# The first modulation tile on TensorE in a decoder layer on one core: w_ada's first tile with rows on partitions, x's last square on VectorE

## The chip, the cores and the metric

The kernel runs on one core of a Trainium2 chip, as one program on its five engines: TensorE (PE, matrix products into PSUM; PEld are its weight loads), VectorE (DVE), ScalarE (ACT), GpSimd (POOL) and SyncE (SP), whose queue issues nearly all DMA transfers. Each engine works through its own instruction list in order, and the engines meet at semaphores. The metric is the device time of one execution in microseconds; lower is better.

## What is computed

One layer over 512 tokens of 1024 features, in float32. A conditioning vector c gives, through silu and the matrix w_ada, a shift, a scale and a gate. x is normalised, modulated by scale and shift, and multiplied by w_in. Its eight column groups feed block-sparse attention and a short gated convolution, whose results are normalised, gated, joined, multiplied by w_out and added to x.

```python
mod = jax.nn.silu(c) @ w_ada + b_ada
shift, scale, gate = jnp.split(mod, 3, axis=-1)
h = rmsnorm(x, g_norm) * (1.0 + scale[:, None, :]) + shift[:, None, :]
proj = h @ w_in
q, k, v, z_attn, b_g, c_g, h_c, z_conv = jnp.split(proj, splits, axis=-1)
...
y = jnp.concatenate([y_attn, y_conv], axis=-1) @ w_out
x = x + gate[:, None, :] * y
return rmsnorm(x, g_final)
```

## The kernel before

Features are cut into 8 tiles of 128 (KT), tokens into 4 tiles of 128 (TT). Every float32 product of the layer is made of three fast ones, with each operand split into a high part (rounded) and a low part (the rest): high by low, low by high, high by high.

The **head phase** treats the 8 feature tiles one after the other, as chunks 0 to 7. For chunk j, TensorE (head_chunk) multiplies h's tile j with 896 columns of w_in: the four token tiles of v, and 128 columns each of q, k and the convolution's C, seven products of 512 columns, each in three terms, 21 matmuls. They add up in seven PSUM banks over all chunks. After the head phase come 25 "units" of 24 matmuls, the attention's scores and values, and the output projection.

For each chunk the other engines make the operands:
- VectorE (mod_half) multiplies a tile of w_ada, laid out with the output features on partitions and the 1024 inputs along the row, by silu(c) copied to all partitions (c_bc), and sums along the row: once for scale (into acc), once for shift (into sh). ScalarE makes gs from acc (1 + scale, times g_norm, with b1 holding the constant part).
- ScalarE makes h's high part h_hi and the whole h32 from x's columns with gs and sh; VectorE makes the low part h_lo. The weights are split likewise into w_hi (ScalarE, for chunk 0 POOL) and w_lo (VectorE).
- For chunks 0 and 1, x's columns come from x itself: x is loaded by token tiles (xt), its squares are summed on ScalarE (square_x), POOL takes the power -1/2 (rstd), VectorE scales the first three tiles (scale_x) and ScalarE the last one (scale_last_x, 128 columns at a time), and TensorE transposes them into PSUM (x_turned; bank 0 for chunk 0, bank 7 for chunk 1). Later chunks load transposed columns and multiply them by `rows`, rstd turned into a row by TensorE and copied from PSUM by VectorE.

The order of everything is written out by hand per engine. On TensorE, ahead of chunk 0, stand eight transposes that spread silu(c), two matmuls of zeros (keep_warm, of 512 and 256 columns), the transposes of x's tiles with those of the sine and cosine tables between them (x_tiles, table), one more keep_warm, rstd's transposes, the last x tile, and a last keep_warm. Chunk 0 starts when the first half of its h_hi is there. SP issues x's four tiles, w_ada's first tile in two halves (ada0), w_in's first rows in two parts, then the next tiles in turn.

Of the kernel before, what the change touches and what calls it, by code (L numbers as in the profile page):

```python
# [7 lines left out]
ALU = mybir.AluOpType  # L8
# [37 lines left out]
def build(nc, x, xcols_d, prm_d, ada0_d, ada_d, whead_d, wslots_d, gfin_d, out):  # L46
# [27 lines left out]
    with ExitStack() as ctx:  # L74
# [119 lines left out]
        x_sq, x_rstd, x_norm, x_norm3, x_tr, x1_ok = sem("x_sq"), sem("x_rstd"), sem("x_norm"), sem("x_norm3"), sem("x_tr"), sem("x1_ok")  # L194
# [82 lines left out]
        def _(sp):  # L277
# [14 lines left out]
            for m in range(TT):  # L292
                sp.dma_start(xt[:, m, :], x[m * P:(m + 1) * P, :]).then_inc(x_in[m], 16)
            for two in range(2):
                sp.dma_start(ada[0][:, two, :], ada0_d[two]).then_inc(a01_in[two], 16)
# [89 lines left out]
        def _(act):  # L385
# [37 lines left out]
            square_x(1)  # L423
            copy_c_half(0)
            copy_c_half(1)
            square_x(2)
# [4 lines left out]
            square_x(3)  # L431
            def scale_last_x(lo, hi):

                nc.scalar.activation(xt[:, TT - 1, lo:hi], xt[:, TT - 1, lo:hi], ACT.Copy, scale=rstd[:, TT - 1:TT]
                                     ).then_inc(x_norm3, 1)

# [4 lines left out]
            act.wait_ge(x_rstd, TT)  # L441
            scale_last_x(0, P)
            for j in range(KT):
                act.wait_ge(mod_step, 2 * j + 1)

                nc.scalar.activation(gs[:, j:j + 1], acc[:, j:j + 1], ACT.Identity, scale=prm[:, C_GN + j:C_GN + j + 1],
                                     bias=b1[:, j:j + 1]).then_inc(mod_ok, 1)
                if j:
                    head_w(j)
# [13 lines left out]
                if j == 0:  # L463
                    half = S // 2
                    nc.scalar.activation(h_hi[:, j, 0:half], bank(0, 0, half), ACT.Identity, scale=gs[:, j:j + 1],
                                         bias=sh[:, j:j + 1]).then_inc(hhi_half, 1)
                    nc.scalar.activation(h_hi[:, j, half:], bank(0, half), ACT.Identity, scale=gs[:, j:j + 1],
                                         bias=sh[:, j:j + 1]).then_inc(hhi_ok, 1)
                else:
# [4 lines left out]
                if j == 0:  # L474
                    scale_last_x(P, XW)
# [208 lines left out]
        def _(pool):  # L684
# [10 lines left out]
            for m in range(TT):  # L695
                pool.wait_ge(x_sq, m + 1)
                nc.gpsimd.tensor_scalar(ssx_e[:, m:m + 1], ssx[:, m:m + 1], EPS, None, ALU.add).then_inc(pool_step, 1)
                pool.wait_ge(pool_step, 4 + m)
# [81 lines left out]
        def _(dve):  # L780
# [28 lines left out]
            def mod_half(j, two):  # L809
                if j < 2:  # L810
                    src = ada[j]
                    dve.wait_ge(a01_in[2 * j + two], 16)
                    if j == 0:
# [373 lines left out]
        def _(pe):  # L1187
# [15 lines left out]
            def keep_warm(w):  # L1203

                nc.tensor.matmul(bank(6, 0, w), ident[:, :], mask[:, 0:w], start=True, stop=True)

            keep_warm(BANK)
            keep_warm(2 * P)

# [10 lines left out]
            def x_tiles():  # L1220
                for m in range(TT - 1):
                    if m == 2:
                        table(0)
                        table(1)
# [3 lines left out]
                keep_warm(2 * P)  # L1228

                pe.wait_ge(x_rstd, TT)  # L1230
# [4 lines left out]
                pe.wait_ge(x_norm3, 1)  # L1235
                x_turned(0, TT - 1).then_inc(x_tr, 1)
# [14 lines left out]
            def head_chunk(j):  # L1251
                operands = list(head_operands(j))
                if j == 0:

# [3 lines left out]
                    pe.wait_ge(hhi_half, 1)  # L1258
# [245 lines left out]
```

## Time and profile before

| | us |
|---|---|
| median of 3 runs | 258.96 |
| lowest, highest run | 258.91, 259.29 |
| the profiled execution: its own time | 259.06 |
| its span in the profile | 257.3 |
| TensorE busy | 245.9 (96% of the span) |
| VectorE busy | 212.5 (83%) |
| ScalarE busy | 139.6 (54%) |
| GpSimd busy | 132.6 (52%) |

The span runs from the first recorded instruction to the last; the execution's own time has 1.8 us more around it. In a timeline row the first number is the start, the second the time from the start to the end of the group; matmuls are pipelined, so that starts tell their pace and durations contain a latency.

### The profile page before, as it was taken

Reading aid. Unit: us, or ns where it says so; the run is one execution under the profiler, and the core shown is the slowest. Engines: PE = TensorE matmul, PEld = TensorE weight load, DVE = VectorE, ACT = ScalarE, POOL = GpSimd, SP = SyncE. Lnnn points to the kernel's source line nnn. Section 1 sums busy time; section 2 is a strip of 40 time slices with the busy share of each in tenths; the row PEclk is TensorE's granted clock in tenths of the full one; section 3 lists DMA queues with packets and bytes.
Section 4 is the critical chain, followed back from the end, with each engine's and each line's share of the span. In section 5 each row is a group of like instructions: output and inputs, shape, how many; then the busy total and the mean of one; then the engine's idle time right before and its main releaser. Section 6 shows DMA issues by size and latency. Waiting matters only on the chain.

```text
span 257.3 us, 3570 instructions
## 1 busy us (share of the span) xinstructions
PE 245.9 (96%) x1184; PEld 203.1 (79%) x1184; DVE 212.5 (83%) x344; ACT 139.6 (54%) x233; POOL 132.6 (52%) x104
## 2 busy tenths in 40 slices
PE   2999999999999999999999999999999999999991
PEld 2668888888888888788888888888888888888881
DVE  2899999799499975997999699964599879798455
ACT  4975566555278560495553584268693564011342
POOL 2510000396716554527199675927659395792440
PEclk9999999999999999999999999999999999999999
DMA  6999996599714784095944438385226892200034
GB/s 252 397 418 428 412 426 231 201 340 304 232 45 119 247 245 164 5 354 169 294 147 142 137 105 257 94 262 151 92 50 165 319 418 81 82 3 0 41 124 163
DMA packets 18689, 52.20 MB, mean 203 GB/s; under 512 B 3696, under 2 KB 7920, under 8 KB 17392
## 3 DMA queue, kind: packets, MB, share of 16 engines
q1 hardware_dynamic: 18384, 51.67, 57.7%
q10 hardware_dynamic: 288, 0.32, 0.4%
q8 instruction: 9, 0.15, 0.2%
q14 instruction: 8, 0.07, 0.1%
HBM read 40.43 MB, written 2.10 MB: 165 GB/s over the span
## 4 chain that ended last, share of the span: by engine, by line
PE 92%; ACT 2%; DMA 2%; issue 1%; POOL 1%; DVE 0%; POOLq 0%; DVEq 0%; ACTq 0%
PE ps L1189 23%; PE ps L1191 23%; PE ps L1190 23%; PE ps L1271 5%; PE ps L1341 3%; PE ps L1288 2%; PE ps L1294 2%; PE ps L1357 2%; PE ps L1350 2%; PE ps L1292 2%; PE ps L1286 2%; ACT x_junk L394 2%; DMA prm<-in_prm 2%; PE ps L1281 1%; PE ps L1280 1%
## 5 line engine op out<-in xcount | busy, mean ns | idle before, releaser
L716 POOL TENSOR_TENSOR w_lo<-raw,w_hi 128x512 fp32r<-128x512 f32 x58 | 89.4, 1568 | 85.4 <-ACT w_hi L416 50.3
L1189 PE MATMUL ps<-h_lo,w_hi 128*128 128x512 f32 x201 | 78.8, 392 | 0.0
L1191 PE MATMUL ps<-h_hi,w_hi 128*128 128x512 f32 x201 | 78.3, 390 | 0.0
L1190 PE MATMUL ps<-h_hi,w_lo 128*128 128x512 f32 x201 | 78.2, 389 | 0.0
L1189 PEld LDWEIGHTS ps<-h_lo,w_hi 128*128 128x128 f32 x201 | 37.7, 188 | 8.1
L1191 PEld LDWEIGHTS ps<-h_hi,w_hi 128*128 128x128 f32 x201 | 37.7, 188 | 8.1
L1190 PEld LDWEIGHTS ps<-h_hi,w_lo 128*128 128x128 f32 x201 | 37.7, 188 | 7.6
L416 ACT ACTIVATE w_hi<-raw 128x1024 fp32r<-128x1024 f32 x29 | 30.3, 1051 | 6.5 <-DMA raw<-in_wslots 6.5
L517 ACT ACTIVATE probs<-probs,rmin 128x384 f32<-128x384 f32 (+3 forms) x32 | 17.6, 550 | 14.0 <-DVE rmin L963 14.0
L963 DVE CUSTOM_DVE_ANT_0 probs<-mask,ps 128x384 f32<-128x384 f32 (+3 forms) x32 | 13.4, 482 | 7.0 <-PE ps L1341 7.0
L523 ACT ACTIVATE pt_hi<-pt_raw 128x1280 fp32r<-128x1280 f32 x8 | 10.2, 1273 | 10.7 <-DMA pt_raw<-probs 10.7
L723 POOL TENSOR_TENSOR sqsum<-sqsum,sq 128x512 f32<-128x512 f32 x6 | 9.8, 1627 | 8.6 <-ACT sq L540 8.6
L835 DVE CUSTOM_DVE_ANT_0 mod_junk<-ada,c_bc,prm 128x1024 f32<-128x1024 f32 x8 | 13.9, 1734 | 0.2
L656 ACT ACTIVATE sq_junk<-x 128x512 f32<-128x512 f32 (+1 forms) x8 | 4.8, 606 | 16.8 <-DVE x L1130 16.7
L980 DVE TENSOR_TENSOR pt_lo<-pt_raw,pt_hi 128x1280 fp32r<-128x1280 f32 x8 | 13.3, 1666 | 0.4 <-ACT pt_hi L523 0.4
L973 DVE TENSOR_TENSOR probs<-probs,ps 128x384 f32<-128x384 f32 (+3 forms) x32 | 13.4, 480 | 0.3
L716 POOL TENSOR_TENSOR wa_lo<-raw,wa_hi 128x512 fp32r<-128x512 f32 x8 | 13.2, 1670 | 0.5 <-ACT wa_hi L416 0.5
L1190 PE MATMUL ps<-wa_hi,ya_lo 128*128 128x512 f32 (+1 forms) x36 | 13.2, 365 | 0.0
L1191 PE MATMUL ps<-wa_hi,ya_hi 128*128 128x512 f32 (+1 forms) x36 | 13.2, 365 | 0.0
L1189 PE MATMUL ps<-wa_lo,ya_hi 128*128 128x512 f32 (+1 forms) x36 | 13.2, 365 | 0.0
L1189 PE MATMUL ps<-w_lo,yc_hi 128*128 128x512 f32 x32 | 12.5, 390 | 0.0
L1191 PE MATMUL ps<-w_hi,yc_hi 128*128 128x512 f32 x32 | 12.5, 390 | 0.0
(159 smaller groups left out, 473.1 us busy)
## 6 DMA issues: line engine op xcount, KB each, us to landing
raw<-in_wslots SPq DMA_DIRECT2D x33, 512.0 KB, 4.3
ada<-in_ada SPq DMA_DIRECT2D x10, 1024.0 KB, 11.3
pt_raw<-probs SPq DMA_DIRECT2D x32, 160.0 KB, 3.0
raw<-in_whead SPq DMA_DIRECT2D x7, 448.0 KB, 9.2
xt<-in_x SPq DMA_DIRECT2D x4, 512.0 KB, 5.0
ada<-in_ada SPq DMA_DIRECT2D x4, 512.0 KB, 8.1
qd<-qt SPq DMA_DIRECT2D x16, 128.0 KB, 3.6
kd<-kt SPq DMA_DIRECT2D x16, 128.0 KB, 2.9
```

Of the source, the lines that this page charges most:

```text
L416: nc.scalar.activation(slot_place(n)[0], src[:, :], ACT.Copy).then_inc(s_hi, 1)
L517: nc.scalar.activation(token_row(i, h), token_row(i, h), ACT.Exp, scale=-1.0, bias=rmin[:, e:e + 1], accum_out=psums[:, e:e + 1]).then_inc ...
L523: nc.scalar.activation(pt_hi[h][:, :], pt_raw[h][:, :], ACT.Copy).then_inc(p_hi, 1)
L716: ins = nc.gpsimd.tensor_tensor(lo[:, half], src[:, half], hi[:, half].bitcast(F32), ALU.subtract)
L835: dve.tensor_tensor_reduce(junk[:, :], src[:, two, :], c_bc[:, :], 1.0, first, ALU.mult, ALU.add, to).then_inc(mod_step, 1)
L963: dve.tensor_tensor_reduce(token_row(i, h), behind, score, 1.0, 3.0e38, ALU.add, ALU.min, rmin[:, e:e + 1]).then_inc(row_min, 1)
L973: ins = nc.vector.tensor_tensor(token_row(i, h), token_row(i, h), each, ALU.mult)
L980: nc.vector.tensor_tensor(pt_lo[h][:, :], pt_raw[h][:, :], pt_hi[h][:, :].bitcast(F32), ALU.subtract).then_inc(p_lo, 1)
L1189: nc.tensor.matmul(o, a_hi, b_lo, start=start, stop=False)
L1190: nc.tensor.matmul(o, a_lo, b_hi, start=False, stop=False)
L1191: return nc.tensor.matmul(o, a_hi, b_hi, start=False, stop=stop)
L1271: nc.tensor.matmul(o, a_hi, b_hi, start=(j == 0), stop=False)
```

## The change

The first tile of w_ada, for chunk 0, is laid out on the host with input features on partitions. TensorE multiplies it by silu(c) as a column (csilu), 128x128 by 128x1, and adds eight such products for scale (bank 6) and eight for shift (bank 4): first_tile, once for each half of the inputs. VectorE then makes gs and sh of chunk 0 from these two columns. The tile's first half is loaded ahead of x's last tile. VectorE instead of ScalarE squares and scales the last x tile, and the constant is added in the sum rather than by POOL. On TensorE the tables come behind the first three x tiles, first_tile's halves stand ahead of the x tiles and ahead of the last one, both transposes of the last x tile follow each other, and one keep_warm is gone. The copy of `rows` moves to ScalarE. Chunk 1's h_hi is made in two halves as chunk 0's is, and both chunks' orders of products change.

```diff
+            sp.dma_start(ada[0][:, 0, :], ada0_d[0]).then_inc(a01_in[0], 16)
+            sp.dma_start(xt[:, TT - 1, :], x[(TT - 1) * P:TT * P, :]).then_inc(x_in[TT - 1], 16)
+            sp.dma_start(ada[0][:, 1, :], ada0_d[1]).then_inc(a01_in[1], 16)
...
-                        sp.wait_ge(x_sq, TT)
+                        sp.wait_ge(x_sq, TT - 1)
+                        sp.wait_ge(x_sum, 1)
...
             square_x(0)
             square_x(1)
+            square_x(2)
             copy_c_half(0)
-            copy_c_half(1)
-            square_x(2)
...
-            square_x(3)
...
+            copy_c_half(1)
...
-            act.wait_ge(x_rstd, TT)
-            scale_last_x(0, P)
...
-                if j == 0:
+                if j < 2:
...
+                    if j == 0:
+                        act.wait_ge(rows_tr, 1)
+                        nc.scalar.activation(rows[:, :], bank(1), ACT.Copy).then_inc(rows_ok, 1)
...
-                    scale_last_x(P, XW)
...
-            scale_x(0)
-            scale_x(1)
-            scale_x(2)
-            mod_half(0, 0)
-            mod_half(0, 1)
-            dve.wait_ge(rows_tr, 1)
-            nc.vector.tensor_copy(rows[:, :], bank(1)).then_inc(rows_ok, 1)
+            for m in range(TT - 1):
+                scale_x(m)
+            m = TT - 1
+            dve.wait_ge(x_in[m], 16)
+            dve.tensor_tensor_reduce(crow[:, :], xt[:, m, :], xt[:, m, :], 1.0 / D, EPS, ALU.mult, ALU.add,
+                                     ssx_e[:, m:m + 1]).then_inc(x_sum, 1)
+            scale_x(m)
+            dve.wait_ge(first_sums, 1)
+            nc.vector.scalar_tensor_tensor(out=gs[:, 0:1], in0=bank(6, 0, 1), scalar=prm[:, C_GN:C_GN + 1], in1=b1[:, 0:1],
+                                           op0=ALU.mult, op1=ALU.add).then_inc(mod_ok, 1)
+            nc.vector.tensor_tensor(sh[:, 0:1], bank(4, 0, 1), prm[:, C_B:C_B + 1], ALU.add).then_inc(mod_step, 2)
...
+            def first_tile(half):
+                pe.wait_ge(a01_in[half], 16)
+                for k in range(KT // 2):
+                    kt = half * KT // 2 + k
+                    for b, lo in ((6, 0), (4, P)):
+                        lo += 2 * P * k
+                        ins = nc.tensor.matmul(bank(b, 0, 1), ada[0][:, half, lo:lo + P], csilu[:, kt:kt + 1],
+                                               start=(kt == 0), stop=(kt == KT - 1))
+                if half:
+                    ins.then_inc(first_sums, 1)
+
+            pe.wait_ge(cb_ok, 1)
+            first_tile(0)
...
                 for m in range(TT - 1):
-                    if m == 2:
-                        table(0)
-                        table(1)
                     pe.wait_ge(x_norm, m + 1)
                     x_turned(0, m)
                     x_turned(1, m)
-                keep_warm(2 * P)
-
-                pe.wait_ge(x_rstd, TT)
+                table(0)
+                table(1)
+                first_tile(1)
+                pe.wait_ge(x_norm, TT)
+                x_turned(0, TT - 1).then_inc(x_tr, 1)
+                x_turned(1, TT - 1).then_inc(x_tr, 1)
...
-                    order = (2, 3, 4, 5, 0, 1)
+                    order = (2, 3, 4, 5, 1, 0)
                 else:
                     pe.wait_ge(hw_hi, j)
-                    pe.wait_ge(hhi_ok, j + 1)
-                    order = (0, 5, 6, 3, 4, 1, 2)
+                    order = (2, 3, 4, 5, 0, 6, 1) if j == 1 else (0, 5, 6, 3, 4, 1, 2)
+                pe.wait_ge(*((hhi_half, j + 1) if j < 2 else (hhi_ok, j + 1)))
...
+            pe.wait_ge(cb_ok, 2)
+            keep_warm(5, 2 * P)
```

TensorE's list between the first matmuls of zeros and chunk 0. In a row stand the line, the output, the moving operand and the stationary one (in `ps<-csilu,ada` the 128x1 column moves and w_ada's tile is loaded), and the semaphores waited for. Before:

```order
L1205 MATMUL ps<-mask,ident 128x256
L1218 MATMUL ps<-ident,xt 128x128 [waits x_norm]
L1218 MATMUL ps<-ident,xt 128x128
L1218 MATMUL ps<-ident,xt 128x128 [waits x_norm]
L1218 MATMUL ps<-ident,xt 128x128
L1214 MATMUL ps<-ident,sin_k 128x128 [waits trig_k]
```

and the same stretch of the changed kernel:

```order
L1208 MATMUL ps<-mask,ident 128x256
L1219 MATMUL ps<-csilu,ada_109 128x1 [waits a01_in0,cb_ok]
L1219 MATMUL ps<-csilu,ada_109 128x1 x7
L1235 MATMUL ps<-ident,xt 128x128 [waits x_norm]
L1235 MATMUL ps<-ident,xt 128x128
```

Eight one-column matmuls stand ahead of the first transposes of x. Further down TensorE's list, up to the first matmul of chunk 0, before:

```order
L1218 MATMUL ps<-ident,xt 128x128 [waits x_norm]
L1218 MATMUL ps<-ident,xt 128x128
L1205 MATMUL ps<-mask,ident 128x256
L1232 MATMUL ps<-ident,rstd 128x128 [waits x_rstd]
L1232 MATMUL ps<-ident,rstd 128x128 x3
L1218 MATMUL ps<-ident,xt 128x128 [waits x_norm3]
L1205 MATMUL ps<-mask,ident 128x256
L1271 MATMUL ps<-w_hi_53,h_hi 128x512 [waits cb_ok,hhi_half,trig_ok,hw_hi0]
```

and now, from the second table on:

```order
L1231 MATMUL ps<-ident,cos_k 128x128 [waits trig_k]
L1231 MATMUL ps<-ident,cos_k 128x128 x3
L1219 MATMUL ps<-csilu,ada_109 128x1 [waits a01_in1]
L1219 MATMUL ps<-csilu,ada_109 128x1 x7
L1235 MATMUL ps<-ident,xt 128x128 [waits x_norm]
L1235 MATMUL ps<-ident,xt 128x128
L1249 MATMUL ps<-ident,rstd 128x128 x4
L1208 MATMUL ps<-mask,ident 128x256 [waits cb_ok]
L1286 MATMUL ps<-w_hi_53,h_hi 128x512 [waits cb_ok,hhi_half,trig_ok,hw_hi0]
```

The second eight one-column matmuls stand between the tables and the last x tile, and rstd's transposes behind both of that tile's. On VectorE, from the scaling of the first x tiles to the low part of chunk 0's weights (ISA rows are the product with a sum, and its read-out), before:

```order
L840 TENSOR_SCALAR xt<-xt,rstd 128x256 [waits x_rstd] x3
L835 ISA mod_junk,acc<-ada_109,c_bc 128x1024 [waits cb_ok,a01_in0]
L835 ISA acc 128x1
L835 ISA crow,sh<-ada_109,c_bc,prm 128x1024 [waits mod_step,cb_ok,a01_in1]
L835 ISA sh 128x1
L848 COPY rows<-ps 128x512 [waits rows_tr]
L862 TENSOR_TENSOR w_lo_59<-raw_65,w_hi_53 128x896 [waits hw_hi0]
```

and now:

```order
L839 TENSOR_SCALAR xt<-xt,rstd 128x256 [waits x_rstd] x3
L845 ISA crow,ssx_e<-xt 128x1024 [waits x_in3]
L845 ISA ssx_e 128x1
L839 TENSOR_SCALAR xt<-xt,rstd 128x256 [waits x_rstd]
L849 SCALAR_TENSOR_TENSOR gs<-ps,prm,b_129 128x1 [waits first_sums]
L851 TENSOR_TENSOR sh<-ps,prm 128x1
L865 TENSOR_TENSOR w_lo_59<-raw_65,w_hi_53 128x896 [waits hw_hi0]
```

One product with a sum is left of two, over x instead of w_ada, and the two one-column operations that follow wait for TensorE.

## Rows read from the trace of the kernel before

**Rows 1.** The page: granted clock in 40 slices; engines' shares of the last chain.

```profile
PEclk9999999999999999999999999999999999999999
...
PE 92%; ACT 2%; DMA 2%; issue 1%; POOL 1%; DVE 0%; POOLq 0%; DVEq 0%; ACTq 0%
```

**Rows 2.** Busy us of PE, PEld, DVE, ACT, POOL; then clock, DMA, GB/s.

```profile
24.00:251.00 227.00, 227.00 (x1103) 188.87 (x1102) 191.90 (x300) 121.08 (x200) 125.49 (x84) 1.00 0.55 186
```

**Rows 3.** Timeline at chunk 0's start: start, us, engine, line, operation, idle before.

```profile
13.01 0.28 PE L1218 MATMUL ps<-ident,xt 128*128 128x128 f32 x1
...
13.40 0.56 ACT L465 ACTIVATE h_hi<-ps,sh,gs 128x256 fp32r<-128x256 f32 x1 [0.22 <-PE ps L1218]
...
14.11 0.47 PE L1271 MATMUL ps<-w_hi,h_hi 128*128 128x512 f32 x1 [0.39 <-ACT h_hi L465]
...
14.15 1.09 DVE L862 TENSOR_TENSOR w_lo<-raw,w_hi 128x896 fp32r<-128x896 f32 x1 [0.26 <-POOL w_hi L709]
```

**Rows 4.** Timeline: first matmuls of chunks 1 and 2; VectorE's first products of two chunks.

```profile
19.24 0.47 PE L1271 MATMUL ps<-h_hi,w_hi 128*128 128x512 f32 x1
...
24.09 0.39 PE L1271 MATMUL ps<-h_hi,w_hi 128*128 128x512 f32 x1
...
25.27 1.22 DVE L835 CUSTOM_DVE_ANT_0 mod_junk<-ada,c_bc 128x1024 f32<-128x1024 f32 x1
...
30.02 1.22 DVE L835 CUSTOM_DVE_ANT_0 mod_junk<-ada,c_bc 128x1024 f32<-128x1024 f32 x1
```

**Rows 5.** Timeline of VectorE: two small operations, then chunk 0's two products.

```profile
4.72 0.17 DVE L792 SCALAR_TENSOR_TENSOR b<-prm 128x8 f32<-128x8 f32 x1 [3.87 <-DMA prm<-in_prm]
...
4.81 0.16 DVE L794 CAST posf<-prm 128x4 f32<-128x4 int32 x1
...
10.51 1.22 DVE L835 CUSTOM_DVE_ANT_0 mod_junk<-ada,c_bc 128x1024 f32<-128x1024 f32 x1
...
11.91 1.28 DVE L835 CUSTOM_DVE_ANT_0 crow<-ada,c_bc,prm 128x1024 f32<-128x1024 f32 x1 [0.17 <-DVE acc L835]
```

**Rows 6.** Timeline: ScalarE's last square, POOL's power, a scaling, a bank's copy.

```profile
10.16 1.05 ACT L394 ACTIVATE x_junk<-xt 128x1024 f32<-128x1024 f32 x1
...
11.89 0.57 POOL L699 TENSOR_TENSOR rstd<-ssx_e,nhalf 128x1 f32<-128x1 f32 x1
...
12.50 0.40 ACT L434 ACTIVATE xt<-xt,rstd 128x128 f32<-128x128 f32 x1
...
15.88 0.60 ACT L477 ACTIVATE xt<-ps 128x512 f32<-128x512 f32 x1 [0.50 <-PE ps L1218]
```

**Rows 7.** SP's issue; two DMA issues, last number us to landing.

```profile
2.58 1.09 SPq L295 DMA_DIRECT2D ada<-in_ada  x2
...
xt<-in_x SPq DMA_DIRECT2D x1, 512.0 KB, 6.2
...
ada<-in_ada SPq DMA_DIRECT2D x1, 512.0 KB, 6.9
```

**Rows 8.** Weight loads of keep_warm (busy us, mean ns); timeline of TensorE's transposes.

```profile
L1205 PEld LDWEIGHTS ps<-mask,ident 128*128 128x128 f32 x8 | 1.8, 264 | 1.0 <-issue 1.0
...
9.37 1.06 PE L1218 MATMUL ps<-ident,xt 128*128 128x128 f32 x4
...
10.22 0.73 PE L1214 MATMUL ps<-ident,sin_k 128*128 128x128 f32 x4
...
10.79 0.60 PE L1214 MATMUL ps<-ident,cos_k 128*128 128x128 f32 x4
...
11.22 0.38 PE L1218 MATMUL ps<-ident,xt 128*128 128x128 f32 x2
```

**Rows 9.** Groups by shape: weight loads of 128 and of 64 columns, mean ns.

```profile
L1350 PEld LDWEIGHTS ps<-pt_hi,v 128*128 128x128 f32 x40 | 6.3, 188 | 0.6
...
L1357 PEld LDWEIGHTS ps<-pt_lo,v 128*64 128x64 f32 x16 | 1.6, 136 | 0.0
```

**Rows 10.** Timeline: weight loads around the scores' 128-column matmuls.

```profile
69.93 0.19 PEld L1341 LDWEIGHTS ps<-kd,qd 64*128 64x128 f32 x2
...
70.04 0.19 PEld L1341 LDWEIGHTS ps<-kd,qd 64*128 64x128 f32 x2
```

More of the change, by code:

```diff
@@ L193, in build @@
         c_silu, cb_out, cb_ok = sem("c_silu"), sem("cb_out"), sem("cb_ok")
-        x_sq, x_rstd, x_norm, x_norm3, x_tr, x1_ok = sem("x_sq"), sem("x_rstd"), sem("x_norm"), sem("x_norm3"), sem("x_tr"), sem("x1_ok")
+        x_sq, x_sum, x_rstd, x_norm, x_tr, x1_ok = sem("x_sq"), sem("x_sum"), sem("x_rstd"), sem("x_norm"), sem("x_tr"), sem("x1_ok")
+        first_sums = sem("first_sums")
         angle, trig_k, trig_tr, trig_ok = sem("angle"), sem("trig_k"), sem("trig_tr"), sem("trig_ok")
@@ L462, in _ @@
                     act.wait_ge(hlo_ok, j - 1)
-                if j == 0:
+                if j < 2:
                     half = S // 2
-                    nc.scalar.activation(h_hi[:, j, 0:half], bank(0, 0, half), ACT.Identity, scale=gs[:, j:j + 1],
+                    nc.scalar.activation(h_hi[:, j, 0:half], xs[:, 0:half], ACT.Identity, scale=gs[:, j:j + 1],
                                          bias=sh[:, j:j + 1]).then_inc(hhi_half, 1)
-                    nc.scalar.activation(h_hi[:, j, half:], bank(0, half), ACT.Identity, scale=gs[:, j:j + 1],
+                    nc.scalar.activation(h_hi[:, j, half:], xs[:, half:], ACT.Identity, scale=gs[:, j:j + 1],
                                          bias=sh[:, j:j + 1]).then_inc(hhi_ok, 1)
+                    if j == 0:
+                        act.wait_ge(rows_tr, 1)
+                        nc.scalar.activation(rows[:, :], bank(1), ACT.Copy).then_inc(rows_ok, 1)
                 else:
@@ L695, in _ @@
             for m in range(TT):
-                pool.wait_ge(x_sq, m + 1)
-                nc.gpsimd.tensor_scalar(ssx_e[:, m:m + 1], ssx[:, m:m + 1], EPS, None, ALU.add).then_inc(pool_step, 1)
-                pool.wait_ge(pool_step, 4 + m)
+                if m < TT - 1:
+                    pool.wait_ge(x_sq, m + 1)
+                    nc.gpsimd.tensor_scalar(ssx_e[:, m:m + 1], ssx[:, m:m + 1], EPS, None, ALU.add).then_inc(pool_step, 1)
+                    pool.wait_ge(pool_step, 4 + m)
+                else:
+                    pool.wait_ge(x_sum, 1)
                 nc.gpsimd.tensor_tensor(rstd[:, m:m + 1], ssx_e[:, m:m + 1], nhalf[:, 0:1], ALU.pow
@@ L812, in mod_half @@
                     dve.wait_ge(a01_in[2 * j + two], 16)
-                    if j == 0:
+                    if two == 0:
                         dve.wait_ge(cb_ok, 2)
@@ L840, in scale_x @@
                 nc.vector.tensor_scalar(xt[:, m, 0:XW], xt[:, m, 0:XW], rstd[:, m:m + 1], None, ALU.mult).then_inc(x_norm, 1)
-            scale_x(0)
-            scale_x(1)
-            scale_x(2)
-            mod_half(0, 0)
-            mod_half(0, 1)
-            dve.wait_ge(rows_tr, 1)
-            nc.vector.tensor_copy(rows[:, :], bank(1)).then_inc(rows_ok, 1)
+            for m in range(TT - 1):
+                scale_x(m)
[8 more added lines that the diff above has]
+            nc.vector.tensor_tensor(sh[:, 0:1], bank(4, 0, 1), prm[:, C_B:C_B + 1], ALU.add).then_inc(mod_step, 2)
             def scale_columns(j):
@@ L1201, in _, with keep_warm @@
             pe.wait_ge(mask_ok, 1)
-            def keep_warm(w):
-                nc.tensor.matmul(bank(6, 0, w), ident[:, :], mask[:, 0:w], start=True, stop=True)
-            keep_warm(BANK)
-            keep_warm(2 * P)
+            def keep_warm(b, w):
+                nc.tensor.matmul(bank(b, 0, w), ident[:, :], mask[:, 0:w], start=True, stop=True)
+            keep_warm(6, BANK)
+            keep_warm(6, 2 * P)
+            def first_tile(half):
[10 more added lines that the diff above has]
+            first_tile(0)
             def table(n):
@@ L1253, in head_chunk @@
                 if j == 0:
+                    operands.pop()
                     pe.wait_ge(hw_hi0, 1)
@@ L1302, in _ @@
             x_tiles()
-            keep_warm(2 * P)
+            pe.wait_ge(cb_ok, 2)
+            keep_warm(5, 2 * P)
             for j in range(KT):
@@ L1463, in host_layout @@
             ada[j, :, two] = w_ada[:, of].T
+    ada0 = np.stack([w_ada[:, D:D + P], w_ada[:, 0:P]], axis=1).reshape(2, 4, P, 2 * P).transpose(0, 2, 1, 3).reshape(2, P, D)
     head = np.concatenate([np.arange(start["V"], start["V"] + A), cols("Q0"), cols("K0"), cols("C0")])
@@ L1482, in host_layout @@
     xcols = v["x"][0, :, 256:].T.reshape(6, P, 512).transpose(1, 0, 2)
-    return [("x", v["x"][0]), ("xcols", xcols), ("prm", prm), ("ada0", ada[0].transpose(1, 0, 2)),
+    return [("x", v["x"][0]), ("xcols", xcols), ("prm", prm), ("ada0", ada0),
             ("ada", ada[1:]), ("whead", whead), ("wslots", np.ascontiguousarray(np.stack(slots))),
```

27 lines of the change are left out of this document (7 added, 20 removed).

## The prediction

> **What bounds the kernel now.** I read the totals first, then the waits of TensorE in time, then the microseconds before its first real matmul. TensorE carries 92% of the chain that ended last [rows 1]. Between 24 and 251 us it is busy 227.00 of 227.00 us [rows 2]: there is no gap in which a delay could be absorbed, so the time is the moment at which the head phase starts, plus a fixed amount of matmul work. The head phase's chunks begin on TensorE at 14.11, 19.24 and 24.09 us [rows 3, 4]. The second chunk takes 4.85 us; the first took 5.13, so 0.28 more, for small waits and one transpose in its middle. VectorE keeps the same pace: its first product of a chunk starts at 25.27 and at 30.02, 4.75 us apart [rows 4]. So whatever starts the first chunk later must delay VectorE's row too, or the other engine sets the pace; I follow both.
>
> What opens the first chunk: the fourth x tile is transposed at 13.01, ScalarE makes the first half of h from 13.40, and TensorE starts 0.71 us after that, at 14.11 [rows 3]. TensorE is not the limit there: it stands idle for 0.39 us before that matmul, for ScalarE [rows 3].
>
> **What the change takes off that path.** VectorE loses two products of 1.22 and 1.28 us [rows 5] and the copy of rows; ScalarE loses the last square (1.05) and two scalings of 0.40 [rows 6]; POOL loses one small add. VectorE gains a square of the last x tile, which I price as the product it resembles, 1.28, one more scaling, 0.40 as on ScalarE, and two operations on one column, which I price by the two small ones that follow each other at 4.72 and 4.81, 0.25 us for both [rows 5]. ScalarE gains the copy of rows, priced by its copy of a bank, 0.60 [rows 6].
>
> The last x tile now comes one place later in the queue. The fifth load is issued at 2.58 and lands 6.9 us later [rows 7], so x's last tile arrives at 9.5; the fourth was issued before 2.58 and lands after 6.2 [rows 7], so the first half of w_ada's tile is there by 8.8. VectorE squares from about 9.8 to 11.1; POOL's power (0.57 [rows 6]) ends at 11.7; the scaling ends at 12.1. The transpose of that tile, at 13.01 now [rows 3], could then start 0.8 us earlier. If nothing else stood in the way the gain would be about that.
>
> **What it puts on TensorE.** first_tile issues 8 matmuls of one column for each half, 16 in all, between the transposes. Each float32 matmul appears in the trace as two: the four calls of keep_warm left 8 weight loads [rows 8]. So there are 16 pairs of weight load and matmul in each half, 32 in all, and every one loads a new 128x128 piece of w_ada. With one column to stream, the load is not hidden behind anything. Its price is the unknown of this case. No row shows a one-column matmul. The nearest ones:
> - A load of 128 columns takes 188 ns, of 64 columns 136 [rows 9]. The difference, 52 ns for 64 columns, makes 104 ns for 128, and the rest is a latency that can overlap.
> - In the scores, the six 128-column matmuls have nothing wide to hide behind: the loads of successive pairs start at 69.93 and 70.04 [rows 10], 0.11 us apart, though 128 columns stream in half of that. They use half the rows each, two at once.
> I take **0.11 us a pass**. The lower bound is 0.055, if the two loads of such a pair went one after the other; the upper is 0.19, the whole load, if nothing of it overlaps.
>
> TensorE's speed matters as well. Four transposes take 0.85 us from 9.37 to 10.22, and 0.43 from 10.79 to 11.22 [rows 8]: a factor of two, as between the clock's two levels of 1.2 and 2.4 GHz, although the page shows a granted clock of nine tenths or more in every slice [rows 1]. The rate doubles at about 10.5. Before that a pass costs 0.21.
>
> Now the queue, from 9.37, when keep_warm is through (unchanged). The first half's tile is there (8.8), and c's first half, which ScalarE copies right after the third square, is done by then too.
> - first_tile(0): 5 passes at 0.21 up to 10.5, then 11 at 0.11: ends 11.63.
> - 6 transposes of x and 8 of the tables at 0.11: 1.54, to 13.17. Their inputs are ready, since the same transposes ran by 11.3 before [rows 8].
> - first_tile(1): 16 passes, 1.76, to 14.93. Its tile, one place behind x's, has long landed.
> - The transposes of x's last tile stand behind it, though their input has been ready since 12.1. That is the price of the order.
> - VectorE waits for the sums, then makes gs and sh: 0.15 + 0.25, to 15.35. Behind this wait stand the low part of the weights and chunk 1's products.
> - ScalarE's h from 15.4 (the transpose, 0.39 before it as now, is ready at 15.3), first head matmul 0.71 later: **16.1**, against 14.11. That is 2.0 us late.
>
> The first chunk then loses its transpose and most of its waits: 4.85 instead of 5.13, to 20.95 against 19.24, so 1.7 late. Check of VectorE: the low weights start at 15.4 instead of 14.15 [rows 3], 1.25 late. h_lo(0) then has to wait for h32, which on ScalarE now stands behind both halves of h (to 16.5) and the copy of rows (0.60, to 17.1), where before it followed the halves at once; some 0.5 of these are not covered by the product of 1.22 in between. That makes VectorE 1.7 to 1.8 late, and from there it keeps its 4.75 a chunk against TensorE's 4.85: both agree. The second chunk's h in halves (0.56 for a half [rows 3]) buys nothing, since its first half is there at about 20.4, before 20.95. The wait on SP for the new sum costs nothing: in its queue it stands behind the wait for the low weights of chunk 0, which end near 16.5, and the sum is there at 11.1. The loads behind it move by some 1.3 us, like their readers. The keep_warm that is gone is not in the count.
>
> **Sum.** 2.0 for the start, less 0.28 recovered in the first chunk: +1.7 on the profiled execution's 259.06 (span 257.3), which gives 260.8. That execution lies 0.1 over the median of the runs, 258.96, so I predict **260.7**. My range for this case is 260.0 to 261.4.
>
> **Rivals.**
> (a) The pass is cheap, so not slower. What speaks for it: the two half-row loads of [rows 10] may have followed each other, 0.055 each. What speaks against it: the 52 ns per 64 columns of [rows 9]. At 0.055 (0.11 before 10.5), the first half ends at 10.8, the transposes at 12.34, the second half at 13.22, h starts at 13.65 and the head at 14.4: 0.3 late, all recovered in the first chunk, 259.0. At 0.03 the second half ends at 12.45, the head starts at 13.6, and the time is 258.1. So 0.055 is the point from which the sign turns. The Trainium skill ("TensorE: Matmul & The Clock Gate", Back-to-back issue gap) puts matmuls of 1 to 64 columns at some 25 ns from start to start; that section says itself that it leaves the weight loads out. By its figure alone the estimate would be 258.1, and no row here shows such a spacing.
> (b) The slow rate lasts longer. Where full matmuls and transposes ran from 9.37 on, there are now one-column passes, and of the two later keep_warm one is gone. If the rate rises only near 14 us, the first half ends at 12.7, six transposes at 14.0, the tables at 14.9, the second half at 16.65 and the head starts at 17.85: 262.5. If it rises only with the head, 32 passes and 14 transposes at 0.21 put it at 20.2, and the time is about 266. For it: nothing in the trace has run like this. Against it: TensorE's work up to 9.37 is unchanged, and the passes leave no long rest.
> (c) The pass costs a whole load, 0.19 (0.34 before 10.5): first half to 12.9, second to 17.4, head at 18.6, 263.2.
>
> **How the numbers follow.** I give the forecast 0.58, (a) 0.27 (of it 0.14 near 259.0 and 0.13 below), (b) 0.10, (c) 0.05. Within 0.2% is 258.44 to 259.48, about what a measurement of this kernel can tell from no change. So faster 0.13, same 0.14, slower 0.73. The range from 258.5 to 263.2 leaves out the faster part (0.13) and the larger half of (b), 0.07.
>
> **What the profile after would show.** 32 records of one-column matmuls (16 + 16) starting 0.11 us apart, 0.21 before about 10.5; VectorE idle before gs, released by TensorE; the transposes of x's last tile long after its scaling; the first head matmul near 16.1, the second chunk near 21.0, the third near 25.8, and no waits of TensorE after that. A spacing near 0.03 to 0.05 with a head start before 14.1 would prove me wrong, as would x's tile or h as the last thing waited for instead of the sums.

## The result, and the profile after

The changed kernel took 260.5 us in the median of six runs, against 259.1 for the kernel before beside it: a ratio of 1.0046 [1.0033, 1.0058], slower by about 1.2 us. Forecast were 260.7 and a loss of 1.7; sign and mechanism came as forecast, the size came out smaller, by a fifth (the profiled execution's 1.37) to three tenths (1.2). Two of the six executions took 266.9 and 267.3, near the 266 that rival (b) gives if the rate rises only with the head, and are left out of the ratio; no profile of one exists. The profiled execution took 260.43 (span 258.6), 1.37 more than the one of before (259.06).

From the page after, the chain that ended last, as in [rows 1]:

```profile
PE 95%; DMA 2%; issue 1%; DVE 0%; POOL 0%; POOLq 0%; DVEq 0%; ACT 0%
```

Busy time of the changed kernel's engines between 24 and 251 us (PE, PEld, DVE, ACT, POOL; then granted clock, DMA, GB/s), as in [rows 2]:

```profile
24.00:251.00 227.00, 227.00 (x1098) 188.50 (x1097) 191.71 (x298) 121.50 (x199) 123.52 (x83) 1.00 0.56 185
```

TensorE's share of the chain has grown from 92% to 95%, and the body is as full as before: 227.00 of 227.00 us. So the loss lies ahead of it. TensorE's timeline after, from the first one-column passes to the starts of three chunks (start, us, line, operation, shape, count):

```profile
9.29 2.15 PE L1219 MATMUL ps<-csilu,ada 128*128 128x1 f32 x16
11.30 0.85 PE L1235 MATMUL ps<-ident,xt 128*128 128x128 f32 x6
11.98 0.60 PE L1231 MATMUL ps<-ident,sin_k 128*128 128x128 f32 x4
12.42 0.60 PE L1231 MATMUL ps<-ident,cos_k 128*128 128x128 f32 x4
12.86 1.84 PE L1219 MATMUL ps<-csilu,ada 128*128 128x1 f32 x16
14.56 0.41 PE L1235 MATMUL ps<-ident,xt 128*128 128x128 f32 x2
...
15.82 1.17 PE L1286 MATMUL ps<-w_hi,h_hi 128*128 128x512 f32 x4
...
20.71 1.07 PE L1286 MATMUL ps<-w_hi,h_hi 128*128 128x512 f32 x4
...
25.47 0.39 PE L1286 MATMUL ps<-h_hi,w_hi 128*128 128x512 f32 x1
```

The passes are there, 16 and 16. The second sixteen take 1.70 us from 12.86 to the next group's start at 14.56. The three chunks start at 15.82, 20.71 and 25.47, against 14.11, 19.24 and 24.09 [rows 3, 4]: 1.71, 1.47 and 1.38 late. By the third chunk the delay is the whole difference of the two executions, 1.37.

The other engines' timeline after, from the scaling of x's first three tiles to h:

```profile
8.79 1.03 DVE L839 TENSOR_SCALAR xt<-xt,rstd 128x256 f32<-128x256 f32 x3
9.74 1.22 DVE L845 CUSTOM_DVE_ANT_0 crow<-xt 128x1024 f32<-128x1024 f32 x1
...
11.04 0.55 POOL L698 TENSOR_TENSOR rstd<-ssx_e,nhalf 128x1 f32<-128x1 f32 x1 [1.61 <-DVE ssx_e L845]
11.55 1.12 POOL L708 CAST w_hi<-raw 128x512 fp32r<-128x512 f32 x2
11.62 0.68 DVE L839 TENSOR_SCALAR xt<-xt,rstd 128x256 f32<-128x256 f32 x1 [0.66 <-POOL rstd L698]
...
14.74 0.22 DVE L849 SCALAR_TENSOR_TENSOR gs<-ps,prm,b 128x1 f32<-128x1 f32 x1 [2.44 <-PE ps L1219]
14.87 0.15 DVE L851 TENSOR_TENSOR sh<-ps,prm 128x1 f32<-128x1 f32 x1
...
15.11 0.56 ACT L459 ACTIVATE h_hi<-ps,sh,gs 128x256 fp32r<-128x256 f32 x1 [1.31 <-DVE sh L851]
```

Here the reader sees which operand is last. x's last tile is scaled by 12.30 (11.62 + 0.68) and its transposes run only at 14.56, behind the passes. VectorE then stands idle for 2.44 us, released by TensorE's sums, and ScalarE's h for 1.31, released by sh. The wait that the change removed, ScalarE for the transpose of x [rows 3], has become a wait of two engines for TensorE.

Single passes in TensorE's timeline after, from narrow windows (a record lasts longer than its spacing, so starts are compared):

```profile
9.36 0.35 PE L1219 MATMUL ps<-csilu,ada 128*128 128x1 f32 x1
9.58 0.35 PE L1219 MATMUL ps<-csilu,ada 128*128 128x1 f32 x1
9.79 0.30 PE L1219 MATMUL ps<-csilu,ada 128*128 128x1 f32 x1
9.96 0.36 PE L1219 MATMUL ps<-csilu,ada 128*128 128x1 f32 x2
10.07 0.36 PE L1219 MATMUL ps<-csilu,ada 128*128 128x1 f32 x2
```

The starts lie 0.22 and 0.21 us apart up to 9.8 and 0.11 from 9.96 on. The rate doubles near 9.9, not near 10.5 as in the kernel before.

### The profile page after: what moved, and what is told of

It is laid out like the page before. It is cut to its first block, busy times and chain, and to the rows that moved or that the text cites. A ratio compares the mean times of both kernels' runs of the same rounds, so it can differ in the third digit from the quotient of the medians.

```text
span 258.6 us, 3624 instructions
## 1 busy us (share of the span) xinstructions
PE 248.2 (96%) x1214; PEld 206.5 (80%) x1214; DVE 211.4 (82%) x344; ACT 138.4 (54%) x230; POOL 130.6 (51%) x103
## 4 chain that ended last, share of the span: by engine, by line
PE 95%; DMA 2%; issue 1%; DVE 0%; POOL 0%; POOLq 0%; DVEq 0%; ACT 0%
PE ps L1192 23%; PE ps L1194 23%; PE ps L1193 23%; PE ps L1286 5%; PE ps L1353 3%; PE ps L1299 2%; PE ps L1305 2%; PE ps L1369 2%; PE ps L1362 2%; PE ps L1297 2%; PE ps L1303 2%; DMA prm<-in_prm 2%; PE ps L1219 1%; PE ps L1208 1%; PE ps L1200 1%
## 5 line engine op out<-in xcount | busy, mean ns | idle before, releaser
L715 POOL TENSOR_TENSOR w_lo<-raw,w_hi 128x512 fp32r<-128x512 f32 x58 | 88.3, 1548 | 90.1 <-ACT w_hi L419 52.2
L834 DVE CUSTOM_DVE_ANT_0 mod_junk<-ada,c_bc,prm 128x1024 f32<-128x1024 f32 x8 | 14.5, 1810 | 0.2
L652 ACT ACTIVATE sq_junk<-x 128x512 f32<-128x512 f32 (+1 forms) x8 | 4.8, 606 | 16.1 <-DVE x L1133 15.9
L983 DVE TENSOR_TENSOR pt_lo<-pt_raw,pt_hi 128x1280 fp32r<-128x1280 f32 x8 | 12.2, 1529 | 0.7 <-ACT pt_hi L519 0.4
```

The costliest lines, as they stand in the source:

```text
L715: ins = nc.gpsimd.tensor_tensor(lo[:, half], src[:, half], hi[:, half].bitcast(F32), ALU.subtract)
L834: dve.tensor_tensor_reduce(junk[:, :], src[:, two, :], c_bc[:, :], 1.0, first, ALU.mult, ALU.add, to).then_inc(mod_step, 1)
L983: nc.vector.tensor_tensor(pt_lo[h][:, :], pt_raw[h][:, :], pt_hi[h][:, :].bitcast(F32), ALU.subtract).then_inc(p_lo, 1)
```

## Experiments

My theory: the head phase starts when the 32 passes are through, each pass costs 0.11 us (0.21 at the lower rate), and every microsecond of that start is a microsecond of the result. Its rivals were that a pass is cheap and something else is late, that the lower rate is the cost, and that chunk 1's halves or the load order matter. The load order and the new orders of products had no run of their own. In the profile after, neither the passes nor the square of x's last tile shows idle time for a load (their lines above). "Zeros" below are matmuls of zeros by keep_warm.

**The lower rate taken away.** Zeros start at about 2.2 us, before the transposes of silu(c), and last longer ahead of the passes:

```diff
             pe.wait_ge(ident_ok, 1)
+            pe.wait_ge(mask_ok, 1)
+            keep_warm(6, BANK)
+            keep_warm(6, 2 * P)
+            keep_warm(6, P)
             pe.wait_ge(c_silu, 1)
...
             keep_warm(6, BANK)
-            keep_warm(6, 2 * P)
+            keep_warm(6, BANK)
```

> The changed kernel with TensorE working on zeros from about 2.1 us on, before silu(c) is there (512, 256 and 128 columns), and two of 512 columns ahead of the first passes. Theory: the rate doubles well before the passes, all 32 of them take 0.11 us, the first half starts at about 8.9 (when c's first copy is done) instead of 9.29 and ends near 10.7 instead of 11.19: 0.5 us earlier, 259.8, with no execution near 267. Rival: the rate falls back during the passes, since they hardly stream anything, and the time is 260.3 or more, with executions near 267 as before.

Measured 259.99 (259.81 to 260.76), ratio 1.003 [1.0017, 1.0043]: as expected. TensorE's timeline of this kernel:

```profile
8.95 1.95 PE L1223 MATMUL ps<-csilu,ada 128*128 128x1 f32 x16
...
12.32 1.84 PE L1223 MATMUL ps<-csilu,ada 128*128 128x1 f32 x16
14.02 0.41 PE L1239 MATMUL ps<-ident,xt 128*128 128x128 f32 x2
...
15.28 1.16 PE L1290 MATMUL ps<-w_hi,h_hi 128*128 128x512 f32 x4
...
20.16 1.07 PE L1290 MATMUL ps<-w_hi,h_hi 128*128 128x512 f32 x4
```

The first sixteen now take 1.80 us to the next group's start (2.01 after) and begin 0.34 earlier; the head begins 0.54 earlier, and the profiled execution took 259.96, 0.47 less. What stays of the loss, 0.9 us, isn't the lower rate. The same zeros in the kernel before serve as the control:

> The kernel before, with TensorE working on zeros from 2 us on: the control for the other three. Theory: chunk 0 of the kernel before waits for VectorE's shift and the last x tile, not for TensorE's queue, so the rate before 10.5 us does not count: 258.9 to 259.2. Rival: the earlier high rate is a gain of its own, 0.4 us or more, and what it brought the changed kernel says nothing on the passes.

Measured 259.17 (258.99 to 260.31), 1.0008 [0.9994, 1.0022], with the head at 14.11 as before: the zeros by themselves change nothing there. The profiled execution took 260.25, and most of what it lost lies far behind the head. There TensorE waits once for VectorE (engine, line, what it waited for; us in total, times, longest):

```profile
PE ps L1189 <- DVE m L895: 0.4, 1, 0.4
```

That matmul starts at 169.85. In the kernel before it starts at 169.28 and waits for nothing, and 7 us further on the delay is 0.93. So there is a scatter of about 1 us that has nothing to do with the head's start.

**The lower rate brought back.** Both early keep_warm are taken out of the changed kernel.

```diff
-            keep_warm(6, BANK)
-            keep_warm(6, 2 * P)
```

> The changed kernel without the two matmuls of zeros ahead of the first passes. Theory: TensorE's rate stays at the low of its two levels through passes and transposes, 0.21 us each, until the full matmuls of the head phase have run for some time: the first pass starts near 8.9, the 32 passes and 14 transposes take about 10 us, chunk 0 starts near 20, and the time is 265 to 268. Rival: weight loads and one-column matmuls raise the rate as full matmuls do: the first half starts 0.4 us earlier at the low rate and the time is within 0.7 us of 260.3.

Measured 263.35, 266.6 and 267.79 (a fourth execution took 1422.41): slower, two of the three in the size expected. TensorE's timeline of the profiled execution, at 263.35 the shortest of them:

```profile
9.00 3.54 PE L1217 MATMUL ps<-csilu,ada 128*128 128x1 f32 x16 [2.02 <-ACT c_bc L423]
12.41 1.52 PE L1233 MATMUL ps<-ident,xt 128*128 128x128 f32 x6
...
15.43 2.12 PE L1217 MATMUL ps<-csilu,ada 128*128 128x1 f32 x16
...
18.66 1.17 PE L1284 MATMUL ps<-w_hi,h_hi 128*128 128x512 f32 x4
```

After 2.02 us of idle time the first sixteen take 3.41 to the next group, 0.213 each, and the transposes behind them run at half speed too; the rate rises only within the second sixteen. The head starts 2.84 later than after, and the execution took 2.92 more. So rival (b) of the prediction is a real mechanism, and without the two early keep_warm it came. With them it stayed away in the profiled execution of the changed kernel, but the next run shows that they don't always hold it off.

**The passes halved.** The second half's matmuls are left out, and with them half of each sum.

```diff
-                for k in range(KT // 2):
+                for k in range(0 if half else KT // 2):
...
-                if half:
+                if not half:
                     ins.then_inc(first_sums, 1)
```

> The changed kernel without the second half of its one-column matmuls, so 16 passes instead of 32 (half of the terms of chunk 0's scale and shift are left out). Theory: the passes stand in TensorE's queue on the path that opens chunk 0. Sixteen passes of 0.11 us gone are 1.78 us: the last x tile is transposed at about 12.9 instead of 14.56, chunk 0 starts near 14.0 instead of 15.82, and the time falls from 260.3 to about 258.5. Rival: the passes lie beside the x path or VectorE's work, which would have been as late without them: the time stays within 0.4 us of 260.3.

Measured 259.6 (258.76 to 262.98), 1.0032 [1.0003, 1.006], between theory and rival, and too scattered to decide. TensorE's timeline of the profiled execution (262.98):

```profile
9.25 3.41 PE L1219 MATMUL ps<-csilu,ada 128*128 128x1 f32 x16
12.52 1.52 PE L1235 MATMUL ps<-ident,xt 128*128 128x128 f32 x6
...
17.25 1.28 PE L1286 MATMUL ps<-w_hi,h_hi 128*128 128x512 f32 x4
```

Both early keep_warm are in place, and the rate is low all the same: the sixteen passes take 3.27 us, 0.20 each, and even with half of them the head starts at 17.25. The spans of two more executions are as long (260.3 and 260.4, against 260.0 here and 256.7 to 257.8 of the other seven). So the same edit on top of the zeros:

> The 16-pass version once more, now with TensorE working on zeros from 2 us on, so that its rate is the high one in every run (again half of the terms of chunk 0's scale and shift are left out). To be compared with the 32 passes under the same zeros: 259.99, chunk 0 at 15.28. Theory: 16 passes of 0.11 us gone move the transposes of the last x tile from 14.02 to about 12.3, chunk 0 starts near 13.5 and the time falls by 1.5 to 1.8 us, to about 258.3. Rival: VectorE's or the x path is nearly as late and takes back most of it: 259.2 or more.

Measured 259.23, 0.9994 [0.9981, 1.0006], in two groups, four executions at 258.4 to 258.7 and six at 259.2 to 259.6. Four of the six are longer only outside the span that the profiler records. By the span, eight of the ten lie at 256.5 to 256.8 and two at 257.6 and 257.7; with 32 passes under the same zeros the median is 258.1. So in the eight, sixteen passes less make 1.4 us less. The profiled execution (259.58, span 257.7) is one of the two long ones. Its TensorE timeline, then its windows (columns as in [rows 2]):

```profile
11.82 1.02 PE L1235 MATMUL ps<-ident,cos_k 128*128 128x128 f32 x4
...
14.40 1.68 PE L1290 MATMUL ps<-w_hi,h_hi 128*128 128x512 f32 x4
```

```profile
12.00:14.80 2.80, 2.80 (x13) 2.61 (x13) 2.59 (x5) 2.62 (x6) 0.64 (x2) 0.50 1.01 352
```

The granted clock falls to 0.50, the lower of the two levels (1.2 GHz), after sixteen passes and ten transposes. From 8.88 on TensorE is busy all the while; just ahead of the passes it had been idle for 0.95 us. The second table takes 1.02 instead of 0.60, and the whole run-up is stretched. To tell whether passes and transposes alone let the rate fall, one matmul of zeros (256 columns) stands behind the passes:

```diff
             first_tile(0)
+            keep_warm(1, 2 * P)
```

> The 16-pass version with zeros from 2 us on, and one matmul of zeros of 256 columns more behind the passes (half of the terms of chunk 0's scale and shift are left out). Its executions without it lay in two groups, 258.4 to 258.7 and 259.2 to 259.6, and the profiled one of the second shows the low rate from about 12 to 14.8 us. Theory: passes and transposes alone do not hold the high rate; with 0.43 us of zeros among them it holds, chunk 0 starts near 13.8, and all executions lie within 258.4 to 258.9. Rival: zeros of that length change nothing, and the second group is still there, 0.4 us later.

Measured 258.99 (258.86 to 259.34), 0.9999 [0.999, 1.0008]: one group, with spans of 257.0 to 257.4. That fits the cause but doesn't show it: two long spans in ten can stay away by chance, and the idle time ahead of the passes was only 0.20 us in this profile. The size was 0.3 off. The timeline of this kernel shows why:

```profile
13.12 0.59 ACT L437 ACTIVATE cos_t<-ps 128x512 f32<-128x512 f32 x1
...
13.59 0.57 ACT L459 ACTIVATE h_hi<-ps,sh,gs 128x256 fp32r<-128x256 f32 x1
...
14.30 0.47 PE L1291 MATMUL ps<-w_hi,h_hi 128*128 128x512 f32 x1 [0.28 <-ACT h_hi L459]
```

h has its sums (12.49) and its transpose (12.77) early, and stands behind ScalarE's copy of the cosine table. With sixteen passes the sums are no longer the last thing. The tables are, which the added zeros put some 0.5 us later, and the head starts at 14.30, 0.19 behind the kernel before.

**Sixteen passes more.** On top of the zeros, sixteen passes into a column that nobody reads.

```diff
                 if half:
+                    pe.wait_ge(cb_ok, 2)
+                    for lo in range(0, D, P):
+                        ins = nc.tensor.matmul(bank(5, 0, 1), ada[0][:, half, lo:lo + P], csilu[:, 0:1],
+                                               start=True, stop=True)
                     ins.then_inc(first_sums, 1)
```

> The changed kernel with zeros from 2 us on (259.99, chunk 0 at 15.28) and 8 one-column matmuls more behind the second half, on the same weights and into a column that nobody reads: 48 passes instead of 32. Theory: a pass costs its weight load and stands on the path, so 16 more cost 16 times 0.111 us: chunk 0 starts at 17.05 and the time is 261.7 to 261.9 (more only where the rate falls back). Rival: the passes are partly covered by what VectorE or ScalarE does meanwhile, and the time rises by less than 1.2 us.

Measured 264.2 (262.87 to 266.17), 1.0226 [1.0187, 1.0265]: more than the passes alone. TensorE's timeline of the execution of 262.87, and its window at the head's start:

```profile
13.95 1.93 PE L1228 MATMUL ps<-csilu,ada 128*128 128x1 f32 x16
15.74 0.41 PE L1243 MATMUL ps<-ident,xt 128*128 128x128 f32 x2
...
17.00 2.26 PE L1294 MATMUL ps<-w_hi,h_hi 128*128 128x512 f32 x4
```

```profile
17.00:19.00 2.00, 2.00 (x6) 1.58 (x5) 1.78 (x4) 2.00 (x5) 0.00 (x0) 0.50 0.98 409
```

x's last transposes move from 14.02 to 15.74 and the head from 15.28 to 17.00, 1.72 each, and in the timeline itself the sixteen take 1.79 (13.95 to 15.74): 0.11 a pass either way. Against the 259.96 of the kernel with zeros alone the execution took 2.91 more; the other 1.2 are the first matmuls of the head at the lower clock (2.26 for four instead of 1.16), to which it fell behind the passes.

**The products back on VectorE.** All else of the change is kept; w_ada's tile has its old layout.

```diff
-            dve.wait_ge(first_sums, 1)
...
+            mod_half(0, 0)
+            mod_half(0, 1)
+            dve.wait_ge(mod_step, 2)
...
-            first_tile(0)
...
-                first_tile(1)
```

> The changed kernel with chunk 0's two products back on VectorE, behind its square and its scaling of the last x tile; no one-column matmuls; all other parts of the change are kept. Theory: TensorE is free then (last x tile transposed near 12.9), but VectorE's products run from about 12.2 to 14.8 and gs and sh are ready near 15.1, as late as with TensorE: 260.0 to 260.6. That would say that the square on VectorE and the passes on TensorE each cost about what the other engine gave up. Rival: the passes alone are what costs, and the rest of the change is a gain: the time falls to 258.5 or below.

Measured 263.83 in the median of three executions (262.71 to 264.69; a fourth took 641.3), 1.0173 [1.0145, 1.0202]: missed by some 3.5 us. TensorE's timeline and windows of its profiled execution, 264.69:

```profile
16.36 2.05 PE L1284 MATMUL ps<-w_hi,h_hi 128*128 128x512 f32 x4 [2.52 <-ACT h_hi L459]
```

```profile
14.20:16.30 2.10, 0.00 (x0) 0.00 (x0) 2.06 (x4) 0.65 (x2) 0.00 (x0) 0.76 1.07 432
16.36:21.50 5.14, 5.14 (x12) 4.12 (x13) 4.91 (x8) 4.65 (x9) 0.00 (x0) 0.50 1.02 422
```

VectorE now carries the square and both products, and the head starts at 16.36. That part is 2.25 over before; the rest of the 5.63 is the clock, which falls during the 2.52 us of idle time and stays at 0.50 until past 21.5, twelve matmuls in 5.14 us. To separate the two, six matmuls of zeros fill the idle time:

> The version with both products back on VectorE, now with six matmuls of zeros of 512 columns in the 2.5 us in which TensorE waited for h. Theory: the 264.7 came from the idle time, after which the head phase began at the low rate; with zeros there, chunk 0 starts at the same 16.4 but at the high rate, and the time is 260.6 to 261.2. Rival: the low rate had another cause and the time stays above 262.5.

Measured 262.86 (262.82 to 264.58), 1.0159 [1.0128, 1.0191]: missed again, for a reason of my own. TensorE's timeline:

```profile
13.09 5.32 PE L1209 MATMUL ps<-mask,ident 128*128 128x512 f32 x12
17.84 1.49 PE L1284 MATMUL ps<-w_hi,h_hi 128*128 128x512 f32 x4
```

Each matmul of zeros is two passes of about 0.4 us, since its operands are float32, so six took 4.75 to the head's start where I had reckoned 2.5. ScalarE began h at 15.50, so that the head could have started near 16.2 (0.71 later, as elsewhere); it started at 17.84, behind the zeros. But it ran at the full rate: 262.87 − 17.84 = 245.03, as in the kernel before (244.95). So what the version without the zeros lost behind its start (264.69 − 16.36 = 248.33) was the clock.

**Chunk 1's h in one piece**, on top of the zeros (the condition `j < 2` is `j == 0` again on ScalarE and TensorE):

> The changed kernel with zeros from 2 us on (259.99), with chunk 1's h made whole again instead of in halves. Theory: the halves buy nothing, since TensorE reaches chunk 1 later than the whole h is there: 259.8 to 260.2. Rival: TensorE waits for the whole h, and the time rises by 0.3 us or more.

Measured 259.74 (259.63 to 260.99), 1.0035 [1.0023, 1.0048]: the halves buy nothing. From the head's start at 15.17 to chunk 1 at 20.04 it takes 4.87; with halves 4.88.

**Half the products on TensorE.** Could a share of the change pay? Shift goes to TensorE in sixteen passes, scale stays VectorE's product, ScalarE scales 128 columns of x's last tile, and the zeros start early.

```diff
+            for kt in range(KT):
+                ins = nc.tensor.matmul(bank(6, 0, 1), ada[0][:, 0, kt * P:(kt + 1) * P], csilu[:, kt:kt + 1],
+                                       start=(kt == 0), stop=(kt == KT - 1))
...
+            nc.vector.tensor_tensor(sh[:, 0:1], bank(6, 0, 1), prm[:, C_B:C_B + 1], ALU.add).then_inc(mod_step, 1)
+            dve.tensor_tensor_reduce(mod_junk[:, :], ada[0][:, 1, :], c_bc[:, :], 1.0, 0.0, ALU.mult, ALU.add,
+                                     acc[:, 0:1]).then_inc(mod_step, 1)
```

> TensorE makes only chunk 0's shift (8 one-column matmuls, 16 passes, all its rows in the fourth load), VectorE makes the scale by its product as before, ScalarE scales the 128 columns of the last x tile that chunk 0 needs, the tables stand ahead of the x tiles, and TensorE works on zeros from 2 us on. Theory: the passes run from 8.9 to 10.7 with nothing waiting for them, VectorE's product ends near 12.3, h starts near 12.7, chunk 0 at 13.4 instead of 14.11 in the kernel before: 258.1, below both kernels. Rival: with chunk 0 earlier, the next products of VectorE or the loads are what is late, and the time is 258.8 to 259.2 as before.

Measured 259.41, 1.0009 [0.9995, 1.0023]: no gain. VectorE's product and POOL's power beside it, in the timeline:

```profile
11.01 1.22 DVE L854 CUSTOM_DVE_ANT_0 mod_junk<-ada,c_bc 128x1024 f32<-128x1024 f32 x1
...
11.10 1.53 POOL L701 TENSOR_TENSOR rstd<-ssx_e,nhalf 128x1 f32<-128x1 f32 x1 [1.61 <-DVE ssx_e L848]
```

One power on 128x1 took 1.53 us, where it takes 0.55 with VectorE idle, and x's scaling waited for it. So the product was held until the power is through (`dve.wait_ge(x_rstd, TT)` ahead of it):

> The version with the shift on TensorE and the scale on VectorE, with VectorE's product held back until POOL's power of the last x tile is done. In the run without this, the power took 1.53 us beside the product instead of 0.55, and chunk 0 started at 14.27. Theory: alone the power takes 0.55 again and ends at 11.6, the product ends at 12.9, h starts near 13.2, chunk 0 near 13.9: 258.5, 0.5 below the kernel before. Rival: the 0.6 us for which the product is held back eat the gain: 259.0.

Measured 259.25, 1.0019 [1.0009, 1.003]. The same stretch:

```profile
11.00 0.55 POOL L701 TENSOR_TENSOR rstd<-ssx_e,nhalf 128x1 f32<-128x1 f32 x1 [1.61 <-DVE ssx_e L848]
...
11.50 2.06 POOL L711 CAST w_hi<-raw 128x512 fp32r<-128x512 f32 x2
11.58 1.61 DVE L855 CUSTOM_DVE_ANT_0 mod_junk<-ada,c_bc 128x1024 f32<-128x1024 f32 x1 [0.52 <-POOL rstd L701]
```

The power is short again, and now the product (1.61) and POOL's cast (2.06, against 1.12 after) stretch each other; the head starts at 14.31 instead of 14.27. No version here that keeps all of the sums beats the kernel before.

## Why the prediction was right, and where its size was off

The time of a profiled execution less the start of its first head matmul, where the head ran at the full rate:

| kernel | head starts | execution | difference |
|---|---|---|---|
| before | 14.11 | 259.06 | 244.95 |
| after | 15.82 | 260.43 | 244.61 |
| zeros early | 15.28 | 259.96 | 244.68 |
| no early zeros | 18.66 | 263.35 | 244.69 |
| h(1) whole, zeros | 15.17 | 259.73 | 244.56 |
| half the passes, zeros early and behind | 14.30 | 259.34 | 245.04 |
| products on VectorE, zeros | 17.84 | 262.87 | 245.03 |
| shift alone on TensorE | 14.27 | 259.59 | 245.32 |
| the same, product held | 14.31 | 259.12 | 244.81 |
| before, zeros early | 14.11 | 260.25 | 246.14 |

The starts span 4.55 us, the differences 0.76 but for the last row, with its late wait for VectorE. That the start decides is shown, save for such a late wait.

- *The price of a pass.* 0.11 was taken between 0.055 and 0.19; the spacing is 0.11, and sixteen passes more cost 1.72 to 1.79, 0.11 each; sixteen less gave 1.4 by the span. 0.21 at the lower rate was right too. Rivals (a) and (c) needed 0.055 or 0.19 and fall. The Trainium skill ("TensorE: Matmul & The Clock Gate", Back-to-back issue gap) gives some 25 ns for matmuls of so few columns, without their weight loads; with a fresh load for each, as here, the spacing is 0.11.
- *The count.* 16 and 16 records, as said: a float32 matmul is two passes.
- *The queue up to the second half.* x's tile was ready at 12.30 (said 12.1), and its transposes started at 14.56 (14.93 for the end of the second half). The scaling, priced at 0.40 by ScalarE's row, took 0.68 on VectorE, which had scaled the first three tiles in 1.03; this one ran beside POOL's casts. Nothing waited for it.
- *The mis-sized term* is the first half: it ended at 11.30 instead of 11.63. It started at 9.29, not 9.37, and the other quarter of a microsecond is the time at which the rate doubles, which I had taken over from the kernel before as 10.5; measured 9.9. That time is not fixed: the profiled execution with half the passes, where TensorE's list is the same through the first sixteen, has it only near 16.8. It was not mine to carry over. The second half took 1.70, not 1.76.
- *From the sums to the head.* Forecast 0.47 and 0.71 us; measured 0.55 (14.56 to 15.11) and 0.71. Head at 15.82 for 16.1.
- *What the first chunk gives back.* 0.28 forecast, 0.24 measured (4.89 for 5.13), and 0.09 more in the next chunk (4.76 for 4.85). So 1.71 − 0.24 − 0.09 = 1.38.
- *VectorE keeps up.* The product that answers to the one at 25.27 [rows 4] starts at 26.64, 1.37 late, as TensorE's third chunk. Its wait for h32 was 0.23 us, where I had 0.5.
- *The halves of chunk 1* buy nothing, as said.
- *Rival (b)* did not come in the profiled execution. Its mechanism is real. It cost 2.9 us in the profiled execution without the early keep_warm and 1.2 behind 48 passes. With half the passes and the keep_warm in place it held the head back to 17.25. The argument against it, that TensorE's work up to 9.37 is unchanged, holds in that run too. So its absence from the profiled execution was in part luck.

The changed kernel thus pays 32 × 0.11 us on the engine that sets the end, to take two products of 1.2 us off VectorE, which had the second one ready at 13.19 [rows 5], 0.2 ahead of h [rows 3].

## What to carry to other kernels

A matrix-vector product on TensorE costs one pass, a weight load and its one-column matmul, per 128x128 tile, and two in float32. Here 32 passes took 3.7 us of the engine that opens the head phase. What of a pass is the load and what the matmul was not separated. Where the engine has no idle time, price a moved operation by its nearest row, and ask when the slower engine's result was actually needed. A price that depends on the clock should be taken with a range for the time at which the clock changes, since that time moves with the edit and from one execution to the next.

## What the runs showed of the hardware

The granted clock reads 1.00 in the early stretch in which passes lie 0.21 us apart, and shows only the falls that come later. The windows after, ahead of and behind 9.9 us (columns as in [rows 2]):

```profile
7.50:9.90 2.40, 2.40 (x8) 1.57 (x6) 2.19 (x9) 2.36 (x5) 1.48 (x3) 1.00 1.03 423
9.90:15.80 5.90, 5.90 (x52) 5.56 (x52) 2.80 (x6) 2.50 (x6) 1.63 (x3) 1.00 1.02 379
```

So the starts of equal instructions tell the rate there, and the clock's column doesn't; the kernel before showed the same in [rows 1, 8].

When the rate first rises is not the same in every execution, even where TensorE's lists are the same up to there. With the zeros early, the eight transposes of silu(c) took 1.71 us to the next group in one (5.31 to 7.02, all 32 passes) and 0.87 in the other (5.18 to 6.05, half the passes).

A TensorE that the profile shows busy without a gap can still fall to the lower clock: 0.50 behind one-column passes and transposes alone (from about 12 us with half the passes, from 16.4 with 48 passes), as behind the idle time of 2.52 us with the products on VectorE. Both had a short idle time ahead of the passes (0.95 and 0.42 us), whose part was not separated.

VectorE and POOL can slow each other: a power of 0.55 us took 1.53 beside a product, a pair of casts 2.06 instead of 1.12, a product 1.61 instead of 1.22. Not every overlap does it. In the kernel before, the last power took 0.57 [rows 6], although VectorE's second product ran beside it from 0.02 us after its start and took its usual 1.28 [rows 5]. Which operand or which order causes it was not separated.
